# Two MLP layers on one core: the down-projection of 14 of 16 units by seven block products instead of eight

## The chip, the cores and the metric

The kernel runs on one core of one Trainium2 chip. The metric is the device time of one execution in microseconds (us). The engines have their usual names here: TensorE (PE in the rows, PEld for its weight loads), VectorE (DVE), ScalarE (ACT), GpSimd (POOL) and SyncE (SP), which starts nearly all transfers.

## What is computed

A model of two blocks on 1024 tokens of width 1024, everything in float32. The change touches only the MLP of the first block's two layers, with a hidden width of 4096:

```python
def sq_relu_mlp(h, w1, w2):
    return jnp.square(jax.nn.relu(h @ w1)) @ w2

def first_block(x, c, ...):
    c_act = jax.nn.silu(c)
    for i in range(DEPTH):                       # DEPTH = 2
        mod = c_act @ ada_w[i] + ada_b[i]
        sh1, sc1, g1, sh2, sc2, g2 = jnp.split(mod, 6, axis=-1)
        ...                                      # mixer
        h = modulate(rmsnorm(x, norm_mlp_g[i]), sh2, sc2)
        x = x + g2[:, None, :] * sq_relu_mlp(h, mlp_w1[i], mlp_w2[i])
    return rmsnorm(x, final_g)
```

## The kernel before

**Precision.** Each float32 operand of a matmul is split into a high part (a copy rounded to the fast float32 type, by ScalarE) and a low part (operand minus high part, by VectorE). A product is three matmuls: high x high, high x low, low x high. All are 128x128 by 128x512.

**Up stage.** The hidden width is cut into 16 units of 256. The first two are computed directly (`first_up`, `first_tile`). The other 14 are called pairs, p = 0 to 13, and each is one 2x2 block product with 7 block products in place of 8 (`PRODUCTS`: S1 T1, A11 B11, S2 T2, S3 T3, A12 B21, A22 T4, S4 B22). The A are blocks of the weights, S1 to S4 sums of them that GpSimd makes for every pair (`weight_sum`; S1, S2 and S4 share one buffer `S_sum`, so each must have been split before the next is made). B and T are blocks and sums of the normalised input, made once. A pair is 7 products x 4 blocks of depth x 3 = 84 matmuls. The results are joined by VectorE's five additions (`join` 0 to 4, called J0 to J4 here), which give the blocks 22, 21 and 12 of the hidden tile; block 11 is product 4's bank itself. ScalarE applies ReLU and square to the four blocks and makes their high parts (`hidden_hi`), VectorE the low parts (`hidden_lo`), SyncE stores them to HBM (`store_block`). Between these stand, after each product q, the high and low part of the next pair's weight operand q (`after(q)`, called a0 to a6).

**Order.** Every engine works through its own list in program order (`walk` calls the same steps for each engine); they meet in semaphores. In `fast`, one pair, TensorE waits before product 5 for J1 and before product 6 for J2, as the banks are used again. GpSimd's S1 for the next pair waits until a6's low part of the pair before is done.

**Modulation passes.** The vectors `mod` of layer 0's second half and of layer 1 are products of `c_act` with 1 MB pieces of `ada_w`, made by VectorE in passes of two instructions of 128x1024 (`ada`), followed after four of them by eight small column sums on TensorE and an addition (`mods`). In layer 0 twelve passes lie between the pairs 1 to 12 and sixteen in the down stage. Layer 1 has none.

**Down stage.** For each of 16 units TensorE makes 16 output tiles (8 of width x 2 halves of the tokens) with 2 x 3 matmuls each, 96 in all (`down`). VectorE multiplies each tile with the gate and adds it to X (`add_to_x`), one 128x512 instruction a tile.

## Time and profile before

| | us |
|---|---|
| median of 3 runs (2567.36 to 2568.35) | 2568.35 |
| the profiled execution, its own time | 2567.97 |
| its span | 2566.2 |
| TensorE busy | 2489.0 (97%) |
| VectorE busy | 1619.9 (63%) |
| ScalarE busy | 987.5 (38%) |
| GpSimd busy | 512.1 (20%) |
| DMA | 396.87 MB, 155 GB/s in the mean |

Busy time is a sum over instructions and says nothing of what waits for what; a row of the order in time gives start, duration, engine, line, and in brackets how long the engine stood idle before it and who released it. The line of an instruction is that of the helper that issues it. Matmuls overlap, so their distance is told by their starts.

### The profile page before, as it was taken

How to read it: one execution, taken by the hardware profiler on the slowest of the kernel's cores; microseconds unless marked ns; L12 is line 12 of the kernel's file. 1: busy time of each engine (PE TensorE's matmuls, PEld its weight loads, DVE VectorE, ACT ScalarE, POOL GpSimd, SP SyncE). 2: the span in 40 equal slices, each digit the busy share in tenths (PEclk: the TensorE clock that was granted, in tenths of full speed). 3: DMA queues.
4: the chain of work that ended last, by engine and by line, in shares of the span. 5: the costliest groups of instructions: out<-in, count | busy, mean ns of one | idle time of the engine just before them, and what ended most of it. 6: DMA issues, size and time to landing. Idle time of an engine off the chain costs nothing.

```text
span 2566.2 us, 32250 instructions
## 1 busy us (share of the span) xinstructions
PE 2489.0 (97%) x11664; PEld 2022.3 (79%) x11664; DVE 1619.9 (63%) x2414; ACT 987.5 (38%) x1622; POOL 512.1 (20%) x427
## 2 busy tenths in 40 slices
PE   8999999999999999999999999999999999999998
PEld 4577788788887888887888788888888897886677
DVE  5888777577776543347655566666652225998873
ACT  2356555200002332335665500001422125887851
...
GB/s 297 266 51 219 214 199 225 322 204 177 194 196 82 226 49 1 130 117 91 188 167 175 256 207 148 148 148 66 115 98 140 148 171 88 99 111 144 171 72 66
DMA packets 219075, 396.87 MB, mean 155 GB/s; under 512 B 59440, under 2 KB 136368, under 8 KB 218928
## 3 DMA queue, kind: packets, MB, share of 16 engines
...
## 4 chain that ended last, share of the span: by engine, by line
PE 79%; DVE 8%; POOL 4%; issue 3%; ACT 3%; DMA 2%; POOLq 0%; SPq 0%; DVEq 0%; ACTq 0%
PE banks L2329 21%; PE banks L2331 20%; PE banks L2330 20%; PE banks L2845 2%; PE banks L2863 2%; PE banks L2420 2%; DMA hidden<-slot 1%; POOL probs L1194 1%; PE banks L2630 1%; PE banks L2632 1%; PE banks L2631 1%; PE banks L2361 1%; PE banks L2832 1%; PE banks L2833 1%; DVE T L1942 1%
## 5 line engine op out<-in xcount | busy, mean ns | idle before, releaser
L2023 DVE SCALAR_TENSOR_TENSOR X<-banks,mod,X 128x512 f32<-128x512 f32 x512 | 380.1, 749 | 236.7 <-PE banks L2331 223.1
L2329 PE MATMUL banks<-Hhi,Whi 128*128 128x512 f32 x1248 | 496.3, 398 | 11.8 <-DVE U L1965 5.4
L2330 PE MATMUL banks<-Hlo,Whi 128*128 128x512 f32 x1248 | 490.0, 393 | 0.0
L2331 PE MATMUL banks<-Hhi,Wlo 128*128 128x512 f32 x1248 | 489.6, 392 | 0.0
L2329 PE MATMUL banks<-MB,Whi 128*128 128x512 f32 x1024 | 402.8, 393 | 9.1 <-DVE X L2023 8.8
L2330 PE MATMUL banks<-MB,Whi 128*128 128x512 f32 x1024 | 399.8, 390 | 0.0
L2331 PE MATMUL banks<-MB,Wlo 128*128 128x512 f32 x1024 | 399.6, 390 | 0.0
L1278 ACT ACTIVATE Whi<-stage 128x2048 fp32r<-128x2048 f32 x59 | 112.9, 1914 | 627.7 <-PE banks L2331 610.8
L2329 PEld LDWEIGHTS banks<-Hhi,Whi 128*128 128x128 f32 x1248 | 236.9, 190 | 66.8 <-issue 15.4
L2330 PEld LDWEIGHTS banks<-Hlo,Whi 128*128 128x128 f32 x1248 | 236.8, 190 | 50.9 <-issue 2.4
L2331 PEld LDWEIGHTS banks<-Hhi,Wlo 128*128 128x128 f32 x1248 | 236.8, 190 | 50.3
L2329 PEld LDWEIGHTS banks<-MB,Whi 128*128 128x128 f32 x1024 | 193.1, 189 | 52.7 <-DVE X L2023 11.9
L2331 PEld LDWEIGHTS banks<-MB,Wlo 128*128 128x128 f32 x1024 | 193.0, 188 | 40.4
L2330 PEld LDWEIGHTS banks<-MB,Whi 128*128 128x128 f32 x1024 | 193.1, 189 | 39.3
L1747 DVE TENSOR_TENSOR Wlo<-stage,Whi 128x1024 fp32r<-128x1024 f32 (+1 forms) x93 | 146.5, 1575 | 89.2 <-ACT Whi L1278 88.0
L1194 POOL TENSOR_SCALAR probs<-probs,rden 128x1024 f32<-128x1024 f32 (+2 forms) x128 | 118.6, 927 | 336.5 <-DVE rden L2272 327.0
L2277 DVE TENSOR_TENSOR PTl<-banks,PTh 128x512 fp32r<-128x512 f32 (+2 forms) x256 | 135.4, 566 | 6.8 <-ACT PTh L1660 5.7
L2329 PE MATMUL banks<-T,Whi 128*128 128x512 f32 x336 | 132.4, 394 | 3.6 <-issue 3.6
L1068 POOL TENSOR_TENSOR SUM<-SQ 128x512 f32<-128x512 f32 x8 | 10.7, 1336 | 623.9 <-ACT SQ L1294 623.9
L2845 PEld LDWEIGHTS banks<-const,probs 128*128 128x128 f32 x800 | 88.6, 140 | 56.6 <-DVE PTl L2277 22.5
L2330 PE MATMUL banks<-T,Whi 128*128 128x512 f32 x336 | 132.2, 393 | 0.0
L2331 PE MATMUL banks<-T,Wlo 128*128 128x512 f32 x336 | 131.9, 393 | 0.0
...
## 6 DMA issues: line engine op xcount, KB each, us to landing
stage<-w SPq DMA_DIRECT2D x64, 1024.0 KB, 6.0
hidden<-slot SPq DMA_DIRECT2D x112, 512.0 KB, 2.6
MB<-hidden ACTq DMA_DIRECT2D x56, 1024.0 KB, 5.6
stage<-ada_w SPq DMA_DIRECT2D x48, 1024.0 KB, 6.4
...
stage<-w_in SPq DMA_DIRECT2D x13, 1024.0 KB, 6.1
...
MB<-hidden SPq DMA_DIRECT2D x8, 1024.0 KB, 12.4
```

What stands on the lines that cost most here:

```text
L1194: nc.gpsimd.tensor_scalar(out=row, in0=row, scalar1=rden[:, u % 4:u % 4 + 1], scalar2=1.0, op0=ALU.mult, op1=ALU.mult).then_inc(probs_scal ...
L1278: nc.scalar.activation(Whi[:, T.n["w"] % 2, :], stage[:, s, :], ACT.Copy).then_inc(w_hi, 1)
L1747: ins = nc.vector.tensor_tensor(Wlo[:, w % 2, at], stage[:, u % STAGES, at], Whi[:, w % 2, at].bitcast(F32), ALU.subtract)
L1942: nc.vector.scalar_tensor_tensor(out=lo, in0=sum_place(name, k), scalar=sum_shift(l, name, k), in1=hi.bitcast(F32), op0=ALU.add, op1=ALU.s ...
L2023: nc.vector.scalar_tensor_tensor(out=X[:, k, half(hf)], in0=Dn[:, i % D_BANKS, :], scalar=gate[:, k:k + 1], in1=X[:, k, half(hf)], op0=ALU ...
L2277: nc.vector.tensor_tensor(probs_t(PTl, u, kind, first, m), TP[:, g, 0:m * P].rearrange("p (k q) -> p k q", q=P), probs_t(PTh, u, kind, fir ...
L2329: nc.tensor.matmul(out_bank, whi, xhi, start=start, stop=False, skip_group_check=onto)
L2330: nc.tensor.matmul(out_bank, whi, xlo, start=False, stop=False, skip_group_check=onto)
L2331: return nc.tensor.matmul(out_bank, wlo, xhi, start=False, stop=stop, skip_group_check=onto)
L2420: ins = nc.tensor.matmul(row_bank(cc, h), c_act[:, 2 * q + k:2 * q + k + 1], stage[:, u % STAGES, k * D + h * H:k * D + (h + 1) * H], star ...
L2845: ins = nc.tensor.transpose(TP[:, g, k * P:(k + 1) * P], PE_[:, u % 2, a:a + P], con("ident"))
L2863: ins = nc.tensor.matmul(OB[:, g % 2, :], VT[:, e, k, :], x[:, g % 2, k, :], start=k == tiles[0] and x is PTh, stop=k == tiles[-1] and x i ...
```

## The change

The 14 pairs are now multiplied in the same way in the down stage. After each pair the four sums T1, T3, T2, T4 of its hidden blocks are made by GpSimd (`sum_of_m`) during the next pair, and seven operands (B11, B21, B22 and the four T), split into high and low parts, are stored as one set per pair (`operands`, 3.67 MB) where four blocks were stored before. ScalarE and VectorE split them in `operand_of_m` and `operand_lo_of_m`. The modulation passes of the up stage move to pairs 2 to 13.

The down stage of the 14 pairs is a list of 30 tasks (`TASKS`). A task takes one of four column pairs d of the output and two neighbouring pairs j of the hidden width (one at the two ends): 7 products of 3 matmuls for each j, 42 in all, into seven banks. VectorE adds each bank to one of 28 totals in SBUF (`add_total`; ScalarE copies in tasks 1 to 3). The weight operands of a task are made during the task before: sums and four of seven low parts by GpSimd, high parts by ScalarE, the rest by VectorE, each 128x256. The operand sets are read back into a ring of three; the set for pair j = i+2 is loaded after task 2i+1. Of layer 0's sixteen passes one lies in each even task from 2 to 26 and in tasks 5, 11 and 17 (`late_pass`, after the third addition); their column sums come before tasks 7, 13, 19 and 27. At the end GpSimd joins the totals (`finish_totals`), and VectorE adds the results to X (`share_of_x`) beside the two direct units, whose 32 tiles are done as before but partly into totals.

```diff
             ("A12", "B21", "A", False), ("A22", "T4", "C", False), ("S4", "B22", "D", False))
 BLOCKS = (("22", 1, 1), ("11", 0, 0), ("21", 1, 0), ("12", 0, 1))
+RIGHT = tuple(right for _, right, _, _ in PRODUCTS)
+STORED = PAIRS - 1
+TURN = (0, PAIRS - 1) + tuple(range(1, PAIRS - 1))
+WINDOWS2 = tuple((i, tuple(j for j in (i - 1, i) if 0 <= j < PAIRS)) for i in range(PAIRS + 1))
+TASKS = tuple((d, js) for i, js in WINDOWS2 for d in ((2, 3) if i % 2 == 0 else (0, 1)))
+LATE = tuple(sorted([2 * i for i in range(1, PAIRS)] + [2 * i + 1 for i in (2, 5, 8)]))
...
+            def store_operand(l, p, name):
+                sync.wait_ge(m_lo, len(MADE) * l + MADE[p, name])
+                sync.dma_start(operands[p, RIGHT.index(name)], slot_of(name).rearrange("p a n -> p (a n)").bitcast(F32)) \
+                    .then_inc(m_stored[name][0], 16)
+
+            def load_ring(l, j):
+                for stored, per_pair in (m_stored[name] for name in ("T1", "T2", "B11", "B22")):
+                    sync.wait_ge(stored, per_pair * (STORED * l + TURN[j] + 1))
+                sync.dma_start(ring[j % 3][:].rearrange("p q a n -> p q (a n)").bitcast(F32),
+                               operands[TURN[j]].rearrange("q p n -> p q n")).then_inc(ring_in[j % 3], 16)
+
...
+            def task(T, l, t, base, a):
+
+                i = t // 2
+                if t == 0:
+                    sync.wait_ge(product_done, 7 * T.n["f"])
+                    load_ring(l, 2)
+                if a:
+                    n = LATE.index(t)
+                    reach(sync, late_done, n)
+                    sync.dma_start(stage[:, T.n["u"] % STAGES, :].rearrange("p (a n) -> p a n", a=2),
+                                   src_ada(*a)).then_inc(late_in, 16)
+                if t % 2 == 1 and 1 <= i and i + 2 < PAIRS:
+                    sync.wait_ge(*lo_of(l, t, 5))
+                    sync.wait_ge(*lo_of(l, t, 6))
...
+                    load_raw(T, l, i + 2)
+                    sync.wait_ge(task_done, 7 * (len(TASKS) * l + t + 1))
+                    load_ring(l, i + 2)
...
+            def sum_of_m(l, p, name):
+
+                g = PAIRS * l + p
+                if name == "T1":
+                    pool.wait_ge(m_square, 4 * g + 4)
+                    a, b = m_full["12"][:], m_full["11"][:]
+                elif name == "T3":
+                    pool.wait_ge(m_square, 4 * g + 4)
+                    a, b = m_full["22"][:], m_full["12"][:]
+                elif name == "T2":
+                    pool.wait_ge(t_made, 4 * g + 1)
+                    a, b = m_full["22"][:], right_sum_of_m["T1"][:]
+                else:
+                    pool.wait_ge(t_made, 4 * g + 3)
+                    a, b = m_full["21"][:], right_sum_of_m["T2"][:]
+                reach(pool, m_stored[name][0], m_stored[name][1] * (STORED * l + p))
...
             def fast(T, l, p, base, unit, last):
                 if not last:
-                    for name in ("S1", "S3", "S2", "S4"):
-                        weight_sum(T, T.n["f"] + 1, name, unit)
+                    weight_sum(T, T.n["f"] + 1, "S1", unit)
+                    weight_sum(T, T.n["f"] + 1, "S3", unit)
+                if p > 0:
+                    sum_of_m(l, p - 1, "T1")
+                    sum_of_m(l, p - 1, "T3")
+                if not last:
+                    weight_sum(T, T.n["f"] + 1, "S2", unit)
+                if p > 0:
+                    sum_of_m(l, p - 1, "T2")
+                    sum_of_m(l, p - 1, "T4")
+                if not last:
+                    weight_sum(T, T.n["f"] + 1, "S4", unit)
+                else:
+                    task_weight_sums(T, l, 0)
+
...
@@ -1477,25 +1726,74 @@
                 after(0)
                 act.wait_ge(product_done, 7 * g + 2)
                 reach(act, joined, 5 * g - 2)
-                nc.scalar.activation(U1[:], fast_bank("A", g), ACT.Copy).then_inc(first_copied, 1)
+                nc.scalar.activation(spare(base, 0), fast_bank("A", g), ACT.Copy).then_inc(first_copied, 1)
                 after(1)
+                if p > 0:
+                    operand_of_m(l, p - 1, "T3")
+                    operand_of_m(l, p - 1, "T1")
                 after(2)
-                if p < 4:
-                    first_tile(T, l, 4 + p)
+                if p < 2:
+                    first_tile(T, l, 4 + 2 * p)
                 after(3)
                 if last:
+                    task_weights_hi(T, l, 0)
+                squared_relu(T, l, p, 0)
+                operand_of_m(l, p, "B22")
+                if p > 0:
+                    operand_of_m(l, p - 1, "T2")
+                    operand_of_m(l, p - 1, "T4")
+                after(4)
+                squared_relu(T, l, p, 1)
+                operand_of_m(l, p, "B11")
+                if p < 2:
+                    first_tile(T, l, 5 + 2 * p)
+                after(5)
+                squared_relu(T, l, p, 2)
+                operand_of_m(l, p, "B21")
+                after(6)
+                squared_relu(T, l, p, 3)
...
             def fast(T, l, p, base, unit, last):
 
                 g = T.n["f"]
+                U1, U2 = spare(base, 0), spare(base, 1)
 
                 def after(q):
                     if not last:
                         operand_lo(T, g + 1, base, q)
 
                 after(0)
-                if p > 0:
-                    hidden_lo(g - 1, 3)
                 after(1)
                 dve.wait_ge(first_copied, g + 1)
-                join(g, 0, U2[:], 2, "B", U1[:])
+                join(g, 0, U2, 2, "B", U1)
                 after(2)
-                if p < 4:
-                    first_tile(T, l, 4 + p)
+                if p > 0:
+                    operand_lo_of_m(l, p - 1, "T3")
+                if p < 2:
+                    first_tile(T, l, 4 + 2 * p)
...
                 dve.wait_ge(joined, 5 * g + 1)
-                join(g, 1, U1[:], 3, "C", U2[:])
+                join(g, 1, U1, 3, "C", U2)
+                if p > 0:
+                    operand_lo_of_m(l, p - 1, "T1")
+                    dve.wait_ge(t_made, 4 * g - 1)
                 dve.wait_ge(joined, 5 * g + 2)
-                join(g, 2, m_full["22"][:], 0, "D", U1[:])
+                join(g, 2, m_full["22"][:], 0, "D", U1)
                 after(3)
                 if last:
-                    weights_lo(T, T.n["u"], T.n["w"], 0, 2)
-                hidden_lo(g, 0)
+                    for q in range(7):
+                        task_weight_lo(T, l, 0, q)
+                operand_lo_of_m(l, p, "B22")
+                if p > 0:
+                    operand_lo_of_m(l, p - 1, "T2")
+                    operand_lo_of_m(l, p - 1, "T4")
                 after(4)
                 if p == 0:
                     dve.wait_ge(f_lo, 8 * l + 4)
-                join(g, 3, m_full["21"][:], 5, "C", U2[:])
+                else:
+                    dve.wait_ge(t_made, 4 * g)
+                join(g, 3, m_full["21"][:], 5, "C", U2)
+                operand_lo_of_m(l, p, "B11")
+                if p < 2:
+                    first_tile(T, l, 5 + 2 * p)
                 after(5)
-                hidden_lo(g, 1)
-                join(g, 4, m_full["12"][:], 6, "D", U2[:])
+                join(g, 4, m_full["12"][:], 6, "D", U2)
                 after(6)
-                hidden_lo(g, 2)
-                if last:
-                    hidden_lo(g, 3)
-
...
+            def late_pass(T, l, n, cc, q):
+
+                s = T.n["u"] % STAGES
+                if q == 0:
+                    reach(dve, ada_sum, T("mod"))
+                dve.wait_ge(late_in, 16 * (n + 1))
+                if n > 0:
+                    dve.wait_ge(late_done, n)
+                if q == 0:
+                    nc.vector.tensor_scalar(out=ada_acc[:], in0=stage[:, s, 0:D], scalar1=c_act[:, 0:1], scalar2=None,
+                                            op0=ALU.mult).then_inc(ada_half, 1)
+                else:
+                    nc.vector.scalar_tensor_tensor(out=ada_acc[:], in0=stage[:, s, 0:D], scalar=c_act[:, 2 * q:2 * q + 1],
+                                                   in1=ada_acc[:], op0=ALU.mult, op1=ALU.add).then_inc(ada_half, 1)
+                dve.wait_ge(ada_half, T("ada", 1))
+                nc.vector.scalar_tensor_tensor(out=ada_acc[:], in0=stage[:, s, D:2 * D],
+                                               scalar=c_act[:, 2 * q + 1:2 * q + 2], in1=ada_acc[:], op0=ALU.mult,
+                                               op1=ALU.add).then_inc(late_done, 1)
+
...
+            def add_total(l, t, q):
+
+                d = TASKS[t][0]
+                dve.wait_ge(task_done, 7 * (len(TASKS) * l + t) + q + 1)
+                if t == 0:
+                    nc.vector.tensor_copy(total[d][q][:], PS_ALL[:, FAST_BANKS[q], :]).then_inc(task_added, 1)
+                    return
+                dve.wait_ge(*evicted(l, before_on(t), q))
+                nc.vector.tensor_tensor(total[d][q][:], PS_ALL[:, FAST_BANKS[q], :], total[d][q][:], ALU.add).then_inc(task_added, 1)
+
...
+            def task(T, l, t, base, a):
+
+                lows = [q for q in range(7) if t + 1 < len(TASKS) and not on_pool(t + 1, q)]
...
+                    return
+                for q in range(7):
+                    add_total(l, t, q)
+                    if q == 2 and a:
+                        late_pass(T, l, LATE.index(t), *a[1:])
+                    if q == 3 and t == len(TASKS) - 1:
+                        weights_lo(T, T.n["u"], T.n["w"], 0, 2)
+                    if q in (1, 3, 5) and lows:
+                        task_weight_lo(T, l, t + 1, lows[q // 2])
+
...
+            def task(T, l, t, base, a):
+
+                d, js = TASKS[t]
...
+                turns = task_turns(T.n["u"], t)
+                for q in range(7):
+                    pe.wait_ge(*lo_of(l, t, q))
+                    if t == 0:
...
+                    else:
+                        pe.wait_ge(*evicted(l, t - 1, q))
+                    for j in js:
+                        if j == 1:
+                            pe.wait_ge(m_lo, len(MADE) * l + MADE[PAIRS - 1, RIGHT[q]])
+                        else:
+                            pe.wait_ge(*ring_loaded(l, j))
+                    hi, lo = task_operand(T.n["w"], t, q)
+                    for n, j in enumerate(turns):
+                        right = ring[j % 3][:, q]
+                        ins = product(PS_ALL[:, FAST_BANKS[q], :], (hi[:, n, :], lo[:, n, :]), (right[:, 0, :], right[:, 1, :]),
+                                      n == 0, n == len(turns) - 1)
+                    ins.then_inc(task_done, 1)
+
```

GpSimd's list in one pair of layer 0's up stage, before (`S_sum` and `stage` hold weight sums; one row of S3 is `stage<-stage`), from the end of one pair to the end of the next:

```order
L1123 TENSOR_TENSOR S_sum<-stage,S_sum 128x512
L1123 TENSOR_TENSOR S_sum<-stage 128x512
L1123 TENSOR_TENSOR stage<-stage 128x4x128
L1123 TENSOR_TENSOR S_sum<-S_sum,stage 128x512
L1123 TENSOR_TENSOR S_sum<-stage,S_sum 128x512
```

and now, where `full` are the hidden blocks and `m_T` their sums T1 (88), T3 (89), T2 (90), T4 (91):

```order
L1272 TENSOR_TENSOR S_sum<-stage,S_sum 128x512
L1272 TENSOR_TENSOR S_sum<-stage 128x512
L1272 TENSOR_TENSOR stage<-stage 128x4x128
L1322 TENSOR_TENSOR m_T_88<-full_87,full_85 128x512
L1322 TENSOR_TENSOR m_T_89<-full_84,full_87 128x512
L1272 TENSOR_TENSOR S_sum<-S_sum,stage 128x512
L1322 TENSOR_TENSOR m_T_90<-full_84,m_T_88 128x512
L1322 TENSOR_TENSOR m_T_91<-full_86,m_T_90 128x512
L1272 TENSOR_TENSOR S_sum<-stage,S_sum 128x512
```

Four sums of hidden blocks have moved in, two of them ahead of S2.

ScalarE's list in such a pair, from block 22's ReLU to a6's high part, before (`Whi` are the weight operands a4, a5, a6):

```order
L1459 ACTIVATE full22_85<-full22_85 128x512
L1461 ACTIVATE full22_85<-full22_85 128x512
L1464 ACTIVATE slot22_81<-full22_85 128x512
L1440 ACTIVATE Whi_68<-stage_70 128x512
L1459 ACTIVATE full11_86<-banks 128x512
L1461 ACTIVATE full11_86<-full11_86 128x512
L1464 ACTIVATE slot11_82<-full11_86 128x512
L1440 ACTIVATE Whi_68<-stage_70 128x512
L1459 ACTIVATE full21_87<-full21_87 128x512
L1461 ACTIVATE full21_87<-full21_87 128x512
L1464 ACTIVATE slot21_83<-full21_87 128x512
L1440 ACTIVATE Whi_68<-S_sum_93 128x512
```

and the start of that list now, down to a4:

```order
L1711 ACTIVATE full22_84<-full22_84 128x512
L1713 ACTIVATE full22_84<-full22_84 128x512
L1695 ACTIVATE ring1_82<-full22_84 128x512
L1695 ACTIVATE ring1_82<-m_T2_90 128x512
L1695 ACTIVATE ring1_82<-m_T4_91 128x512
L1676 ACTIVATE Whi_68<-stage_70 128x512
```

The high parts of T2 and T4 stand ahead of a4; the rest of the list is as before, with a6 two places later.

VectorE's list in layer 0's tasks 4 and 5 (new in this form; `total` are the totals, `ada_acc` the pass, `Wlo` low parts of the next task):

```order
L2359 TENSOR_TENSOR total_111<-banks,total_111 128x512
L2359 TENSOR_TENSOR total_112<-banks,total_112 128x512
L2326 TENSOR_TENSOR Wlo<-stage,Whi 128x256
L2359 TENSOR_TENSOR total_113<-banks,total_113 128x512
L2340 SCALAR_TENSOR_TENSOR ada_acc<-stage,c_act,ada_acc 128x1024
L2343 SCALAR_TENSOR_TENSOR ada_acc<-stage,c_act,ada_acc 128x1024
L2359 TENSOR_TENSOR total_114<-banks,total_114 128x512
L2326 TENSOR_TENSOR Wlo<-stage,Whi 128x256
```

and SyncE's list for the same stretch, in which `ring` is an operand set:

```order
L988 DMA stage<-w 128x2x1024
L984 DMA ring_81<-operands 128x7x1024
L1028 DMA stage<-ada_w 128x2x1024 x2
L988 DMA stage<-w 128x2x1024
L984 DMA ring_82<-operands 128x7x1024
L1028 DMA stage<-ada_w 128x2x1024
```

The pass stands between the third and the fourth addition, and its load behind that of an operand set.

## Rows read from the trace of the kernel before

**Rows 1.** The page's first part: busy time and share of each engine.
```profile
PE 2489.0 (97%) x11664; PEld 2022.3 (79%) x11664; DVE 1619.9 (63%) x2414; ACT 987.5 (38%) x1622; POOL 512.1 (20%) x427
```
**Rows 2.** Table of stretches: length; busy PE, PEld, DVE, ACT, POOL; PEclk, DMA share, GB/s.
```profile
179.00:464.00 285.00, 274.10 (x1198) 224.85 (x1198) 208.08 (x254) 169.62 (x283) 83.78 (x52) 0.98 0.61 220
...
1191.00:1459.00 268.00, 263.95 (x1149) 217.70 (x1149) 155.19 (x227) 170.19 (x283) 74.67 (x52) 0.99 0.50 183
1459.00:1809.00 350.00, 346.71 (x1548) 286.73 (x1547) 221.40 (x286) 37.57 (x27) 0.00 (x0) 1.00 0.41 147
```
**Rows 3.** TensorE in time around layer 0's first column sums; the stretch's table row (PEclk 0.63).
```profile
280.14 1.95 PE L2350 MATMUL banks<-ones,X 128*128 128x1 f32 x16 [2.26 <-DVE Wlo L1955]
...
284.44 0.63 PE L2329 MATMUL banks<-T,Whi 128*128 128x512 f32 x1
284.87 0.63 PE L2330 MATMUL banks<-T,Whi 128*128 128x512 f32 x1
...
281.00:285.50 4.50, 4.50 (x19) 3.72 (x19) 2.73 (x3) 0.20 (x1) 2.04 (x2) 0.63 0.28 117
```
**Rows 4.** GpSimd in time, layer 1, S1 and S3 of one pair.
```profile
1326.52 1.61 POOL L1123 TENSOR_TENSOR S_sum<-stage 128x512 f32<-128x512 f32 x1 [9.59 <-DVE Wlo L1955]
1328.09 1.29 POOL L1123 TENSOR_TENSOR stage<-stage 128x512 f32<-128x512 f32 x1
```
**Rows 5.** VectorE in time, layer 1: J2; a6's low part, then a0's (A is 1326.29).
```profile
1317.65 0.69 DVE L1965 TENSOR_TENSOR full<-banks,U 128x512 f32<-128x512 f32 x1
...
1325.68 0.69 DVE L1955 TENSOR_TENSOR Wlo<-S_sum,Whi 128x512 fp32r<-128x512 f32 x1
1326.29 0.69 DVE L1971 TENSOR_TENSOR slot<-full,slot 128x512 fp32r<-128x512 f32 x1
1328.90 1.02 DVE L1955 TENSOR_TENSOR Wlo<-S_sum,Whi 128x512 fp32r<-128x512 f32 x1 [1.93 <-ACT Whi L1440]
```
**Rows 6.** ScalarE in time, layer 1: product 1's copies; first ReLU, a6, a0 between.
```profile
1311.41 0.60 ACT L1480 ACTIVATE U<-banks 128x512 f32<-128x512 f32 x1 [1.59 <-PE banks L2331]
...
1318.38 0.63 ACT L1459 ACTIVATE full<-full 128x512 f32<-128x512 f32 x1 [0.89 <-DVE full L1965]
...
1325.02 0.63 ACT L1440 ACTIVATE Whi<-S_sum 128x512 fp32r<-128x512 f32 x1
...
1328.24 0.63 ACT L1440 ACTIVATE Whi<-S_sum 128x512 fp32r<-128x512 f32 x1 [0.54 <-POOL S_sum L1123]
1330.45 0.60 ACT L1480 ACTIVATE U<-banks 128x512 f32<-128x512 f32 x1 [1.58 <-PE banks L2331]
```
**Rows 7.** GpSimd in time, layer 0, a pair with a pass.
```profile
310.08 1.60 POOL L1123 TENSOR_TENSOR S_sum<-S_sum,stage 128x512 f32<-128x512 f32 x1 [1.83 <-DVE Wlo L1955]
313.57 1.29 POOL L1123 TENSOR_TENSOR S_sum<-stage,S_sum 128x512 f32<-128x512 f32 x1 [1.89 <-DVE Wlo L1955]
...
325.02 2.27 POOL L1123 TENSOR_TENSOR stage<-stage 128x512 f32<-128x512 f32 x1
```
**Rows 8.** VectorE in time, layer 0: low part beside GpSimd, join, a6, a0 after the pass.
```profile
310.46 1.77 DVE L1955 TENSOR_TENSOR Wlo<-stage,Whi 128x512 fp32r<-128x512 f32 x1
...
313.86 0.69 DVE L1965 TENSOR_TENSOR U<-banks,U 128x512 f32<-128x512 f32 x1 [0.43 <-PE banks L2331]
...
322.62 0.69 DVE L1955 TENSOR_TENSOR Wlo<-S_sum,Whi 128x512 fp32r<-128x512 f32 x1
...
328.30 0.68 DVE L1955 TENSOR_TENSOR Wlo<-S_sum,Whi 128x512 fp32r<-128x512 f32 x1
```
**Rows 9.** Groups by form: GpSimd's additions of 1024 columns: busy, mean ns.
```profile
L1089 POOL TENSOR_TENSOR XSQ<-XSQ 128x1024 f32<-128x1024 f32 x4 | 9.4, 2350 | 10.1 <-ACT XSQ L1334 10.1
```
**Rows 10.** VectorE in time, one instruction of a pass in layer 0's down stage.
```profile
494.96 1.28 DVE L1725 SCALAR_TENSOR_TENSOR acc<-stage,c_act,acc 128x1024 f32<-128x1024 f32 x1
```
**Rows 11.** Transfers: GB/s in 40 slices of 446 to 464 us; loads in 495 to 700.
```profile
GB/s 155 437 400 200 209 319 328 282 246 218 282 419 410 382 382 391 410 428 382 437 419 428 428 428 428 401 428 382 437 428 428 428 428 428 410 419 401 419 428 428
...
stage<-w SPq DMA_DIRECT2D x10, 1024.0 KB, 4.8
```

490 lines of the change are left out of this document (356 added, 134 removed).

## The prediction

> **What bounds the kernel now.** I read the page's busy line first: TensorE is busy for 97% of the span, VectorE for 63% [rows 1]. Only the two MLPs change, so next comes the table of four stretches [rows 2]: the up stage of layer 0 (179 to 464 us) and of layer 1 (1191 to 1459), and the down stage of each (350 us). TensorE is busy for 96% of the first and for 98 to 99% of the others: 264 of 268 us in layer 1's up stage, 347 of 350 in its down stage. So TensorE's stream is the bound in both stages. Its rate is in ScalarE's copies of product 1, one per pair: 1311.41 and 1330.45 [rows 6], 19.04 us for 84 matmuls, 0.2267 us each. What the change asks of the other engines decides, because they come close to that 19.04 already.
>
> **1. Matmuls removed.** A direct unit of the down stage is 16 tiles x 2 x 3 = 96 matmuls, a unit by block products 4 x 7 x 3 = 84. 14 units x 12 x 2 layers = 336 fewer, x 0.2267 = **-76.2 us**, all on the path if TensorE stays the bound.
>
> **2. The up stage.** Each pair now also makes the four sums T1, T3, T2, T4 of its hidden blocks (GpSimd, 128x512) and splits seven operands in place of four. What matters is the circle from one pair to the next. I call A the end of the last VectorE low part of a pair (a6). GpSimd's S1 may only start after A; S2 waits for a0's low part; join 2 (J2) now waits for T2; and behind J2 ScalarE has a row of work that ends with a6's high part, then a6's low part, the next A. In order, from rows of a pair without a modulation pass:
> Before, counted from A = 1326.29 [rows 5]: S1 ends at 1.84 and S3 at 3.09 [rows 4]; a0 starts at 2.61 and is held up until 3.56 [rows 5]. The old order then needs only a low part, S2, a1, J0, a2 and J1 before J2; by the same steps its J2 would start at 7.8 and the first ReLU behind it at 8.5. The tail is 1318.38 to 1325.02, 6.64 us for 11 operations [rows 6], and 1.27 more for a6: a circle of 16.4, so there were 2.6 us to spare per pair.
> Two things are read for the new order. First, a GpSimd sum and a VectorE instruction with both inputs in SBUF take turns: the VectorE low part at 310.46 took 1.77 us in place of 0.69 because the sum of 310.08 ran, and the sum of 325.02 took 2.27 in place of 1.29 [rows 7, 8]. The one that waits goes next. A join (one input in PSUM) is not held up: 0.69 at 313.86, while the sum of 313.57 ran its usual 1.29 [rows 7, 8]. Second, the steps: 1.25 us for a sum, 0.61 for a low part or join, 0.12 + 0.66 from a sum over the high part to the low part [rows 4 to 6].
> New circle: S1 1.84, S3 3.09, a0 3.6, T1 4.8, a1 5.3, T3 6.5, S2 7.8, T2 9.1 beside the high part of a2, a2 9.6, T4 10.85, T3's low part 11.4, J1 12.0 beside S4 (12.6), T1's low part 13.1, J2 starts 13.1, first ReLU at +0.73 = 13.8. The tail has T2's and T4's high parts more: 6.64 + 2 x 0.53 = 7.7; then 0.66 + 0.61 for a6. **22.8 us a pair**, against 19.04 of TensorE, which now waits some 4 us in each pair, before product 5 (for J1). Bounds: if VectorE were served first, T4 and S4 would be behind J2 and it is 21.1; with 0.15 us more per turn, 24.
> A pair with a modulation pass (layer 0, twelve of them): the two passes push a0 from 2.61 to 5.07 behind A (323.23 to 328.30) [rows 8], with S1 and S3 between them [rows 7]; less the 0.5 that S3 held up a0 anyway, +2.0: **24.8 us**.
> Sum for layer 1: pair 0 as before, 20.4 until its A; pair 1 with its two first tiles (3 high parts and a low part in the tail) 25.3; eleven pairs x 22.8 = 250.8; the last, in which TensorE is 5.5 ahead and no a-operands are made, 13.5. 310 against 268 [rows 2]: **+42**. Layer 0: 21.3 + 25.3 + 11 x 24.8 + 2 for two rounds of column sums + 15.8 = 337, against 285: **+52**.
>
> **3. From up to down.** The first product of the down stage needs the first operand set, 3.67 MB, loaded after product 2 of the last pair, behind 3 MB of weights and 1 MB of stores. Full queues move 400 to 430 GB/s [rows 11], and a load of 1 MB alone takes 4.8: 2.5 of transfer and 2.3 fixed. 7.7/0.415 + 2.3 = 21 us after A, TensorE is there at 13.5, but the weights start at once, so about 5 to 7 of it shows; in layer 0 the loads wait for the last pass as well, 10. Before, some 3 us stood here. **+4 and +9**, bounds 0 and 25 for both.
>
> **4. The tasks, layer 1.** A task is 42 matmuls, 9.52 us. VectorE has 7 additions x 0.62 and 3 low parts of 256 columns x 0.35: 5.4. GpSimd has 8 operations of 256; from 2.35 us for 1024 and 1.29 for 512 columns [rows 9] I estimate 0.76 each, 6.1. ScalarE has 7 x 0.4. All below 9.52, and banks and operands are a task ahead. The set for two tasks later is 3.67/0.415 + 2.3 = 11.1 us, under 19.04. No loss.
>
> **5. The tasks, layer 0.** Here 16 modulation passes lie in the tasks, and the place of their loads is the second big term. SyncE waits for the end of task 2i+1 (E), starts the operand set and right behind it the pass's 1 MB. It lands at (3.67+1.05)/0.415 + 2.3 = E+13.7. VectorE asks for it after the third addition of task 2i+2, at E+4.8, and stands: additions 3 to 6 and the low parts of the next task are queued behind it. The pass is 2 x 1.28 [rows 10] and 0.7 of turns with GpSimd; addition 3 is done at E+17.6. TensorE needs that bank at 9.52 + 4.08 = E+13.6: **4.0 us** of stall. This is so at tasks 4, 6, ... 24, eleven times. After three of them (6, 12, 18) TensorE must also do the column sums before task 7, 13, 19, and waits for the whole pass: 17.0 - 9.5 = 7.3. 8 x 4.0 + 3 x 7.3 = 54. And the clock: after a gap of 2.26 us and 2 us of single-column matmuls the granted clock of the stretch is 0.63, its lower level of 1.2 GHz for part of it, and matmuls start 0.43 apart [rows 3]. That cost 1.8 us there; I take 1 in each of eleven windows. **+65**. Bounds: 0 if the pass's load does not queue behind the set; 100 at 300 GB/s with the clock falling each time.
> The row shows 400 to 430 GB/s from HBM. By the Trainium skill (SBUF — State Buffer, "Summary: rules for kernel authors") HBM to SBUF should be reckoned at about 358 GB/s; the trace does not agree, and by the page each window would lose 1.8 us more, 20 in all, an estimate from that page.
>
> **6. Ends.** GpSimd joins 28 totals into X's shares (28 sums of 1.3 us, the last 12 beside direct unit 0), VectorE has 16 additions more in two units of 21.8 us, where it had 16 x 0.75. I put 4 us per layer, **+8**, bounds 0 and 20.
>
> **Sum:** -76 + 94 + 13 + 65 + 8 = +104. The profiled execution took 2567.97 (span 2566.2), 0.4 below the median: 2568 + 104 = **2672 us**.
>
> **Rivals.** (a) *The circle is as computed, but the passes' loads are on time* (packets of several loads of a queue mixed, or a shorter set): term 5 is 0 to 10, 2612. For it: single loads land in 4.8 us. Against: everything is on one queue, in order. (b) *The circle closes in about 20 us, the passes stall*: 2568 - 76 + 15 + 13 + 65 + 8 = 2593. (c) *The other side, faster: GpSimd's sums and VectorE's low parts do not hold each other up, since they read other tiles.* Place: between A and J2. Without turns S2 ends at 6.7, T2 at 8.0, J2 starts at 10.6, and the circle is 20.2, about +15 in both layers together. It decides once the loads of term 5 are on time as well: below a mean of 21.3 us a pair the removed matmuls win; 2568 - 76 + 15 + 13 + 8 = 2528. For it: before, most sums ran undisturbed. Against: 1.77 and 2.27 in [rows 7, 8]. (d) *TensorE falls to the lower clock in each pair's gap of 4 us*: its stream would be 1.8 longer per pair; there are 4 to spare, so this alone costs nothing, but with late loads in layer 1's tasks too it ends near 2730.
>
> **Chances.** Forecast 0.55, (a) 0.17, (b) 0.08, (c) 0.12, (d) 0.08. A measurement of this kernel tells 0.2% (5 us) from no change. Faster 0.13, within 0.2% 0.03, slower 0.84. The range goes from (b) to between the forecast's upper bounds and (d), 2590 to 2725, and leaves out (c) and half of (d).
>
> **What would show it.** In the new profile: ScalarE's copies of product 1 some 22.8 us apart in layer 1 and 24.8 in layer 0 (19.04 would sink term 2); TensorE's wait for a join, one per pair; GpSimd S1, S3, T1, T3, S2, T2 in a row with VectorE's low parts lengthened; in layer 0's down stage about eleven waits of TensorE for VectorE's additions of 4 us with the modulation load as VectorE's releaser, none in layer 1, where the tasks should follow each other at 9.52; the granted clock below 1.0 around the gaps. Wrong would be: pairs at 19 us; a load of a pass that lands 5 us after its issue; or tasks of layer 1 above 10 us, which would mean a bound (the operand set, GpSimd at 256 columns) that I took as covered.

## The result and the profile after

The changed kernel took **2739.72 us** (median of 4 runs, 2738.82 to 2741.12), the kernel before 2567.86 beside it: ratio 1.0667, 95% interval 1.0654 to 1.068. It is slower by 172 us. I had forecast slower by 104, with a range up to 2725; the sign was right, the size and the range were not.

The page's first part, as in [rows 1]:

```profile
PE 2490.6 (91%) x11328; PEld 2005.9 (73%) x11328; DVE 1717.2 (63%) x2616; ACT 1127.3 (41%) x2140; POOL 1117.3 (41%) x1043
```

TensorE has 336 instructions less and yet the same busy time, mainly because matmuls at the lower clock start 0.43 us apart in place of 0.23. The table of stretches, as in [rows 2] (length; busy PE, PEld, DVE, ACT, POOL; PEclk, DMA share, GB/s): layer 0's pairs, the wait for the first operand set, the 30 tasks; then the same for layer 1.

```profile
185.40:518.40 333.00, 287.93 (x1164) 233.45 (x1164) 253.97 (x288) 182.12 (x323) 174.24 (x110) 0.91 0.60 223
518.40:531.00 12.60, 1.63 (x16) 1.57 (x15) 3.27 (x7) 5.58 (x14) 0.00 (x0) 0.70 1.03 416
531.00:907.80 376.80, 307.86 (x1241) 250.31 (x1241) 210.49 (x327) 82.46 (x224) 185.52 (x227) 0.88 0.56 213
1335.00:1638.40 303.40, 273.07 (x1128) 220.51 (x1128) 202.49 (x263) 182.68 (x324) 156.79 (x110) 0.95 0.55 206
1638.40:1650.00 11.60, 0.16 (x2) 0.07 (x1) 2.29 (x4) 4.75 (x12) 0.00 (x0) 0.70 1.03 421
1650.00:1927.80 277.80, 270.56 (x1176) 223.08 (x1176) 172.96 (x291) 82.49 (x224) 176.11 (x227) 0.98 0.60 227
```

Set against the same places of before (from the first copy of product 1 to the last matmul of the pairs, to the first of the down stage, to its end), with the removed matmuls at 38.1 us a layer, this gives the account of the spans, 2737.0 - 2566.2 = 170.8:

| | forecast | measured |
|---|---|---|
| matmuls removed | -76 | -76 |
| pairs, layer 0 / layer 1 | +52 / +42 | +54.6 / +41.9 |
| from up to down, layer 0 / 1 | +9 / +4 | +12.3 / +11.4 |
| tasks, layer 0 / 1 | +65 / 0 | +103.4 / +11.2 |
| ends, both layers | +8 | +9.4 |
| elsewhere | 0 | +2.9 |

The rows of the tasks need a word. As in the forecast, the part of before in them is 1344 matmuls at 0.2267 and, in layer 0, four rounds of column sums of 1.7. The kernel before also lost time to short waits there: its 1344th matmul of the down stage started 319.1 us behind the first in layer 0 and 310.3 in layer 1, where 311.5 and 304.8 are reckoned. Divided at that matmul, the tasks are +96 and +6, and ends and elsewhere together +25.

The term for the pairs stands within 3 us; the tasks of layer 0 hold 38 of the 67 us that were missed, those of layer 1 another 11 (31 and 6 when divided at that matmul, and then the ends hold 17). Who releases TensorE (total us, times, longest):

```profile
PE banks L2737 <- DVE spare L2263: 67.1, 24, 5.0
PE banks L2737 <- issue: 41.2, 10, 5.3
PE banks L3010 <- DVE ada_acc L2343: 24.4, 3, 8.7
PE banks L2737 <- DMA ring<-operands: 22.4, 2, 11.4
...
PE banks L2737 <- DVE Wlo L2326: 10.3, 2, 5.3
```

The first row is J1 in the pairs. "issue" stands (in eight of the ten) for the gaps in layer 0's tasks: their last wait is for an addition that ends at that very moment.

**The circle in the pairs.** VectorE and ScalarE in one pair of layer 1 (the lines answer to [rows 5, 6]; A is 1445.01, behind the low part of the last a6):

```profile
1453.51 1.05 DVE L2253 TENSOR_TENSOR Wlo<-S_sum,Whi 128x512 fp32r<-128x512 f32 x1 [2.55 <-ACT Whi L1676]
1454.48 1.77 DVE L2273 TENSOR_TENSOR ring<-m_T,ring 128x512 fp32r<-128x512 f32 x1
1456.17 0.68 DVE L2263 TENSOR_TENSOR spare<-banks,spare 128x512 f32<-128x512 f32 x1
1456.78 1.15 DVE L2273 TENSOR_TENSOR ring<-m_T,ring 128x512 fp32r<-128x512 f32 x1
1457.85 0.68 DVE L2263 TENSOR_TENSOR full<-banks,spare 128x512 f32<-128x512 f32 x1
...
1458.56 0.63 ACT L1711 ACTIVATE full<-full 128x512 f32<-128x512 f32 x1 [4.57 <-DVE full L2263]
...
1466.82 0.69 DVE L2253 TENSOR_TENSOR Wlo<-S_sum,Whi 128x512 fp32r<-128x512 f32 x1 [1.00 <-ACT Whi L1676]
```

J2 starts at A + 12.8 (forecast 13.1), the first ReLU at A + 13.5 (13.8), the next A comes at 1467.43, A + 22.4 (22.8). T3's low part (1454.48) takes 1.77 in its turns with GpSimd. The copies of product 1 are 22.38 to 22.42 us apart eight times in a row; only the first pairs and the last three differ.

**Layer 0's tasks.** SyncE's queue, TensorE and VectorE around task 4 (its first bank was full at 569.7, the task before ended at 568.3, which is E):

```profile
568.34 0.37 SPq L984 DMA_DIRECT2D ring<-operands  x1
568.76 17.34 SPq L1028 DMA_DIRECT2D stage<-ada_w  x2
```
```profile
586.40 0.77 PE L2737 MATMUL banks<-ring,Whi 128*128 128x512 f32 x1 [4.49 <-issue]
```
```profile
582.52 1.51 DVE L2340 SCALAR_TENSOR_TENSOR ada_acc<-stage,c_act,ada_acc 128x1024 f32<-128x1024 f32 x1 [9.29 <-DMA stage<-ada_w]
584.07 1.63 DVE L2343 SCALAR_TENSOR_TENSOR ada_acc<-stage,c_act,ada_acc 128x1024 f32<-128x1024 f32 x1
585.62 0.68 DVE L2359 TENSOR_TENSOR total<-banks,total 128x512 f32<-128x512 f32 x1
```

The load of the pass goes out behind the operand set ("x2" takes in the issue for task 5's pass at 585.72), VectorE stands 9.29 us for it and starts at E + 14.2, the fourth addition ends at 586.3, and there TensorE goes on.

### The profile page after: what moved, and what is told of

It reads as the page before. It is cut to its first block and busy times, and to the rows that moved or that the text cites. A ratio compares the mean times of both kernels' runs of the same rounds, so it can differ in the third digit from the quotient of the medians.

```text
span 2737.0 us, 34132 instructions
## 1 busy us (share of the span) xinstructions
PE 2490.6 (91%) x11328; PEld 2005.9 (73%) x11328; DVE 1717.2 (63%) x2616; ACT 1127.3 (41%) x2140; POOL 1117.3 (41%) x1043
## 5 line engine op out<-in xcount | busy, mean ns | idle before, releaser
L2737 PE MATMUL banks<-ring,Whi 128*128 128x512 f32 x784 | 319.4, 407 | 69.8 <-issue 37.1
L2359 DVE TENSOR_TENSOR total<-banks,total 128x512 f32<-128x512 f32 x364 | 245.6, 687 | 141.1 <-PE banks L2739 140.8
L2738 PE MATMUL banks<-ring,Whi 128*128 128x512 f32 x784 | 316.2, 403 | 0.0
L2739 PE MATMUL banks<-ring,Wlo 128*128 128x512 f32 x784 | 315.5, 402 | 0.0
L1770 ACT ACTIVATE Whi<-S_sum 128x256 fp32r<-128x256 f32 (+1 forms) x180 | 71.8, 399 | 482.1 <-PE banks L2739 436.0
L2737 PEld LDWEIGHTS banks<-ring,Whi 128*128 128x128 f32 x784 | 155.0, 198 | 107.2 <-issue 63.1
L1374 POOL TENSOR_TENSOR Wlo<-S_sum,Whi 128x256 fp32r<-128x256 f32 (+1 forms) x156 | 118.3, 758 | 252.0 <-ACT Whi L1770 252.0
L2738 PEld LDWEIGHTS banks<-ring,Whi 128*128 128x128 f32 x784 | 154.7, 197 | 32.6
L2739 PEld LDWEIGHTS banks<-ring,Wlo 128*128 128x128 f32 x784 | 153.8, 196 | 33.3
L2253 DVE TENSOR_TENSOR Wlo<-S_sum,Whi 128x512 fp32r<-128x512 f32 x84 | 82.5, 982 | 105.9 <-ACT Whi L1676 105.9
L2045 DVE TENSOR_TENSOR Wlo<-stage,Whi 128x2048 fp32r<-128x2048 f32 (+1 forms) x37 | 83.2, 2250 | 87.4 <-ACT Whi L1519 87.3
L2737 PE MATMUL banks<-T,Whi 128*128 128x512 f32 x336 | 132.9, 396 | 4.1 <-issue 4.1
## 6 DMA issues: line engine op xcount, KB each, us to landing
ring<-operands SPq DMA_DIRECT2D x26, 3584.0 KB, 11.6
```

What stands on the lines that cost most here:

```text
L1374: nc.gpsimd.tensor_tensor(lo, task_source(T.n["u"], t, q), hi.bitcast(F32), ALU.subtract).then_inc(task_pool_lo, 1)
L1770: nc.scalar.activation(task_operand(T.n["w"], t, q)[0], task_source(u, t, q), ACT.Copy).then_inc(task_hi, 1)
L2045: ins = nc.vector.tensor_tensor(Wlo[:, w % 2, at], stage[:, u % STAGES, at], Whi[:, w % 2, at].bitcast(F32), ALU.subtract)
L2253: nc.vector.tensor_tensor(columns_of(lo), operand_source(T.n["u"] % STAGES, q), columns_of(hi).bitcast(F32), ALU.subtract).then_inc(unit_d ...
L2359: nc.vector.tensor_tensor(total[d][q][:], PS_ALL[:, FAST_BANKS[q], :], total[d][q][:], ALU.add).then_inc(task_added, 1)
L2737: nc.tensor.matmul(out_bank, whi, xhi, start=start, stop=False, skip_group_check=onto)
```

## The experiments

All are versions of the changed kernel unless said otherwise. Times are medians.

### 1. The pass's load ahead of the operand set

```diff
                 if t % 2 == 1 and 1 <= i and i + 2 < PAIRS:
+                    if l == 0:
+                        load_late(T, LATE.index(t + 1))
                     sync.wait_ge(*lo_of(l, t, 5))
...
                     load_ring(l, i + 2)
```

`load_late` starts the pass's load, which the task itself now does only at 2, 5, 11, 17 and 26.

> The changed kernel with one thing altered: SyncE starts the load of the next modulation pass ahead of the load of the operand set, not behind it (for the passes of tasks 4 to 24, even ones). All else, the computation too, is unchanged. The changed kernel took 2738.8 us; its 30 tasks of layer 0 ran from 530.96 to 907.79, 376.8 us, of which 266.6 are matmuls at 0.2267. Theory (the pass's load queues behind 3.67 MB of operand set): the load lands some 5 to 6 us after its issue, the pass starts at once after the third addition, the fourth is done about 9 us into the task where TensorE wants the bank at 13.6. The eight gaps of 4.4 to 5.7 us vanish, the three of 8.2 to 9.1 before the column sums shrink to about 2, and most of the matmuls at 0.43 us with them: 376.8 becomes 285 to 295, the kernel 2650 to 2660. Rival (VectorE and GpSimd together have too much to do in a pair of tasks with a pass): VectorE is busy without a break after the third addition and TensorE waits for it all the same, 2720 to 2740. Second rival (the operand set, now 2.5 us later, is the next to be late): gaps with the set as releaser, above 2680.

**2647.77 us**, 92 less and 2 below the expected 2650 to 2660. Layer 0's tasks, table row:

```profile
527.20:813.30 286.10, 279.72 (x1241) 231.47 (x1241) 217.32 (x327) 82.62 (x224) 193.30 (x227) 0.98 0.72 280
```

376.8 became 286.1, and the clock rose from 0.88 to 0.98. The eight gaps and the three waits before column sums are gone, only the sums' own 1.7 us stay (and the wait of task 2, see experiment 7); the pass of task 4 follows the addition ahead of it without a wait. Issue to landing of a pass's load in the tasks, after and here:

```profile
stage<-ada_w SPq DMA_DIRECT2D x15, 1024.0 KB, 13.6
```
```profile
stage<-ada_w SPq DMA_DIRECT2D x15, 1024.0 KB, 6.7
```

The operand set lands at 12.4 in place of 11.6 and nobody waits for it. Both rivals fall: the same work on VectorE and GpSimd, and the same bytes, fit. The place of the load in SyncE's list was the cause of 91 of the 110 us that these tasks took above their matmuls. The edit frees the load from two things at once, the bytes of the set and SyncE's wait for the end of the task: most of these loads now go out 11 to 14 us ahead of the set (task 4: 552.10, the set 565.71), those of tasks 6, 12 and 18 only 1.1 to 1.4 us ahead, and TensorE waits at none of them. For these three the order on the queue alone was thus enough.

### 2. The loads as they were, the pass behind the seventh addition

```diff
-                    if q == 2 and a:
-                        late_pass(T, l, LATE.index(t), *a[1:])
...
+                if a:
+                    late_pass(T, l, LATE.index(t), *a[1:])
```

> The changed kernel with one thing altered: VectorE makes the modulation pass of a task behind the seventh addition and the low parts, not behind the third addition. The loads keep their order. Theory (what costs is that additions and low parts are queued behind a pass that waits for its load): additions 3 to 6 go through, the pass then stands at E+13.7 to E+17 with one task's slack before TensorE wants a bank. The eight gaps of 4.4 to 5.7 vanish with their slow matmuls (about 7 us each, 55 together); the three before column sums, where TensorE waits for the pass itself, remain at 8 to 9 us: 2680 to 2695. Rival (the work of a pass as such, 2.6 to 3.1 us of VectorE in a task, is what TensorE waits for, wherever it stands): the gaps move to the next task and the time stays at 2725 to 2745.

**2704.85 us**, 35 less; I had expected 45 to 60. The eight gaps are gone, as the theory says: it is the additions queued behind the wait that stop TensorE. But the three waits before column sums grew from 8.7, 7.9 and 7.9 us to 12.2, 11.3 and 11.2, and a fourth of 3.4 came before task 27. The first of them:

```profile
608.43 3.57 PE L3010 MATMUL banks<-ones,ada_acc 128*128 128x1 f32 x16 [12.18 <-DVE ada_acc L2343]
```

I had left them at their old size, though the pass they wait for had been moved later by my own edit.

### 3. The low parts of T3 and T1 behind J2

```diff
-                if p > 0:
-                    operand_lo_of_m(l, p - 1, "T3")
...
-                    operand_lo_of_m(l, p - 1, "T1")
                     dve.wait_ge(t_made, 4 * g - 1)
                 dve.wait_ge(joined, 5 * g + 2)
                 join(g, 2, m_full["22"][:], 0, "D", U1)
+                if p > 0:
+                    operand_lo_of_m(l, p - 1, "T3")
+                    operand_lo_of_m(l, p - 1, "T1")
```

> The changed kernel with one thing altered: in the up stage VectorE makes the low parts of T3 and T1 behind J2, not ahead of it (T3's stood ahead of J1). The changed kernel's pairs were 22.39 us apart in layer 1 and about 24.3 in layer 0, with J2 12.8 us after A. Theory (circle through GpSimd's sums and VectorE's low parts, which take turns): T2 ends 9.2 after A, J2 then starts at about 10, 2.5 to 2.8 us earlier, and with it the whole tail: 19.6 to 20 us a pair in layer 1 and 21.5 to 22 in layer 0, in all 24 x 2.6 = 60 us less, 2675 to 2690. Rival (VectorE's total work, 15 us of a pair's 22, or ScalarE's row of 14 operations up to a6 sets the distance): the low parts only move, J3 comes later by what J2 gains, and the pairs stay above 21.8 apart, 2725 to 2740.

**2682.28 us**, 57 less. One pair of layer 1, J2 and the copies of product 1 that bound it:

```profile
1459.58 0.69 DVE L2263 TENSOR_TENSOR full<-banks,spare 128x512 f32<-128x512 f32 x1
```
```profile
1451.83 0.58 ACT L1729 ACTIVATE spare<-banks 128x512 f32<-128x512 f32 x1
1471.68 0.58 ACT L1729 ACTIVATE spare<-banks 128x512 f32<-128x512 f32 x1
```

The a6 low part before it ends at 1449.35, so J2 is at A + 10.2, 2.6 earlier, and the pairs are 19.85 apart, 2.55 less. No work was taken away. VectorE's or ScalarE's total is not what sets the distance.

### 4. a6's high part right behind a5's

```diff
                 after(5)
+                after(6)
                 squared_relu(T, l, p, 2)
                 operand_of_m(l, p, "B21")
-                after(6)
                 squared_relu(T, l, p, 3)
```

> The changed kernel with one thing altered: ScalarE makes the high part of a6 right behind that of a5, ahead of block 21's ReLU, square and high part (three operations of 0.65). a6 then waits for product 6 alone. Theory (the tail from J2 to a6, 8.1 us of ScalarE, is part of the circle): A comes 1.9 us earlier, pairs 20.5 apart in layer 1 and 22.4 in layer 0, 2738.8 - 24 x 1.9 = 2693 us, between 2690 and 2705. Rival (product 6, not the row of operations, is what a6 waits for): J2 to the end of product 6 is 0.7 + 2.7, plus 5's rest; if that is above 6 us A moves by less than 0.8 us, 2720 or more.

**2716.18 us**, 24 less, half of what I expected: 1.0 us a pair in place of 1.9, and the pairs are uneven now (20.2 to 22.7). ScalarE's a6, then VectorE's last addition (J4) and its a6 low part in one pair:

```profile
1490.81 0.62 ACT L1676 ACTIVATE Whi<-S_sum 128x512 fp32r<-128x512 f32 x1
```
```profile
1491.63 0.68 DVE L2263 TENSOR_TENSOR full<-banks,spare 128x512 f32<-128x512 f32 x1
1492.23 0.68 DVE L2253 TENSOR_TENSOR Wlo<-S_sum,Whi 128x512 fp32r<-128x512 f32 x1
```

The high part is done at 1491.43, but the low part starts at 1492.23, behind J4 and with no idle time ahead of it: VectorE's own row now ends last. In the changed kernel VectorE stood 1.00 us for the high part there (the row at 1466.82 above), and this 1.00 is what could be won. The steps from A to J2 are as they were (12.96 us for 12.84), so nothing is lost behind A. I had followed only ScalarE's row and not the one beside it.

### 5. GpSimd's T sums over 8 columns

```diff
-                nc.gpsimd.tensor_tensor(right_sum_of_m[name][:], a, b, ALU.subtract).then_inc(t_made, 1)
+                nc.gpsimd.tensor_tensor(right_sum_of_m[name][:, 0:8], a[:, 0:8], b[:, 0:8], ALU.subtract).then_inc(t_made, 1)
```

> The changed kernel with GpSimd's four sums T of hidden blocks made over 8 columns in place of 512 (the rest of each sum is left out: ScalarE's high part repeats the 8 columns, VectorE's low part subtracts the high part from itself, both at full width). All waits, the stores and the order stay. Theory (the sums' time, 1.25 each and more in turns with VectorE, is part of the circle): J2 comes some 4 us earlier after A, the circle falls to about 18.5 and TensorE's 19.04 bounds layer 1; layer 0 comes to 20 to 21. 12 x 3.35 + 12 x 3.5 = 82 less: 2655 us, between 2645 and 2675. Rival (VectorE's and ScalarE's added operand work sets the distance of the pairs, not GpSimd): less than 1 us a pair, 2715 to 2740.

**2654.86 us**, 85 less, inside the expected range. The kernel leaves out 504 of each sum's 512 columns. The copies of product 1 in layer 1:

```profile
1434.17 0.58 ACT L1735 ACTIVATE spare<-banks 128x512 f32<-128x512 f32 x1
1453.05 0.58 ACT L1735 ACTIVATE spare<-banks 128x512 f32<-128x512 f32 x1
```

18.9 apart, TensorE without a gap (why 18.9 and not the 19.04 of before, no run shows). All operand work of ScalarE and VectorE was still there at full width, and all waits. So the whole loss of the pairs in layer 1 goes with the time of the four GpSimd sums on the circle: their own 1.25 us each and what VectorE's low parts lose in turns with them. The run doesn't separate these two.

### 6. Experiments 3 and 4 together

The edits are those of the two.

> The two alterations of the up stage together: the low parts of T3 and T1 behind J2, and a6's high part right behind a5's. The first alone gave 2682.3 us with pairs 19.85 apart in layer 1 and 21.1 to 22.6 in layer 0; the second alone gave 2716.2. Theory (one circle, from which both take away): layer 1 reaches 19.04, TensorE's own time, layer 0 some 20.5: 12 x 0.8 + 12 x 1.2 = 24 less than 2682, 2655 to 2665. Rival (after the first, the circle no longer goes through the tail of ScalarE but through J1 and the banks): 2678 to 2684.

**2663.87 us**, as expected: 76 less than the changed kernel, 18 less than experiment 3 alone. Layer 1's pairs are 19.23 apart, layer 0's mostly 19.8 to 22.6.

### 7. The first operand set ahead of weights and stores

```diff
-                    for j in range(3):
-                        load_raw(T, l, j)
+                    load_raw(T, l, 0)
                     sync.wait_ge(product_done, 7 * g + 3)
                     load_ring(l, 0)
+                    load_raw(T, l, 1)
+                    load_raw(T, l, 2)
                 if p > 0:
                     store_operand(l, p - 1, "T3")
                     store_operand(l, p - 1, "T1")
                 ...
```

> The changed kernel with one thing altered: in the last pair of a layer SyncE starts the first operand set (3.67 MB) behind the first of the three weight units, ahead of the other two (2 MB) and of the stores of T3 and T1, which wait for VectorE. TensorE waited 12.8 us for it in layer 0 and 11.8 in layer 1 (last matmul to first). Theory (the set lands late because of what stands ahead of it on the queue): it starts when product 2 is done, lands 3.67/0.415 + 2.3 = 11.1 later, TensorE's four other products take 10.9 and its waits: the gaps fall to 0.5 to 4 us, 2738.8 - 18 = 2720, between 2716 and 2726. Rival (the loads are limited by bandwidth, and the first tasks then wait for the weights and their sums instead): the gaps move to tasks 1 and 2 and the kernel stays above 2732.

**2731.47 us**: 8 less, between the two expectations. Layer 1, first task and task 2, after and then here:

```profile
1649.96 0.77 PE L2737 MATMUL banks<-ring,Whi 128*128 128x512 f32 x1 [11.44 <-DMA ring<-operands]
1666.37 0.77 PE L2737 MATMUL banks<-ring,Whi 128*128 128x512 f32 x1 [5.02 <-DVE Wlo L2326]
```
```profile
1639.32 0.47 PE L2737 MATMUL banks<-ring,Whi 128*128 128x512 f32 x1 [2.19 <-DMA ring<-operands]
1659.77 0.77 PE L2737 MATMUL banks<-ring,Whi 128*128 128x512 f32 x1 [10.64 <-DVE Wlo L2326]
```

The first wait fell by 9, the second grew by 6. GpSimd shows why:

```profile
1648.73 2.49 POOL L1322 TENSOR_TENSOR m_T<-full,full 128x512 f32<-128x512 f32 x2 [6.94 <-DMA operands<-ring]
```

The last pair's T sums go into the buffers whose contents are stored just before, and these stores now lay behind the loads; the weight sums and low parts of task 2 stand behind the T sums.

### 8. The same, with those stores on ScalarE's queue

```diff
                 operand_of_m(l, p, "B22")
                 ...
+                if last:
+                    store_from_act(l, p - 1, "T3", "T1")
                 after(4)
                 squared_relu(T, l, p, 1)
                 operand_of_m(l, p, "B11")
+                if last:
+                    store_from_act(l, p - 1, "T2", "T4")
```

> The changed kernel with the first operand set ahead (as in the run that did this alone: 2731.5 us), and the last pair's four stores of pair 12's T operands started by ScalarE on its own queue in place of SyncE's. In that run the gap before the set fell to 4.2 and 2.6 us, but the one before task 2 grew to 9.6 and 11.0: GpSimd's T sums of the last pair waited 6.2 us for these stores, which had come to stand behind 5.7 MB of loads. Theory (it is the order on the one queue that moved the wait): on the second queue the stores are done when block 12's square is, the sums start 6 us earlier, the gaps before task 2 fall back to about 4: 2731.5 - 12 = 2720, between 2716 and 2725. Rival (the stores are slow because the bandwidth is shared with the set, whatever the queue): the gaps before task 2 stay above 8 or that before the set grows by what they lose, 2728 or more.

**2727.05 us**, 4 less than experiment 7, 12 expected; with two runs of each, 5.1 and 3.2 us apart, the 4 us stand at the edge of what can be told. In layer 0 the wait of task 2 fell from 9.16 to 4.50, but the first grew from 2.39 to 4.61. In layer 1 the wait of task 2 fell from 10.64 to 9.04 and the first stayed (2.19 and 2.10). There GpSimd waits twice:

```profile
1637.96 2.58 POOL L1322 TENSOR_TENSOR m_T<-full,full 128x512 f32<-128x512 f32 x2 [2.95 <-DMA operands<-ring]
1643.10 2.61 POOL L1322 TENSOR_TENSOR m_T<-full,m_T 128x512 f32<-128x512 f32 x2 [2.55 <-DMA operands<-ring]
```

Layer 0 speaks for both theories in part. Layer 1 fits the rival: the waits stay above 8 us, and in this run's own stretch from 1628 to 1640 us the two queues together moved 388 GB/s at a DMA share of 1.00. That the shared rate is what is left was not tested by itself. The Trainium skill (DMA: Bandwidth & Descriptors, "Queues, rings and completion order") has SyncE's and ScalarE's queues as rings on the same 16 engines, which take turns between them; the 2.2 us that the set lost in layer 0 agree, layer 1 shows no such loss.

### 9. All together

First the edits of 1, 3, 4 and 7, then that of 8 as well.

> All four alterations in one kernel: the passes' loads ahead of the operand sets (91 us less alone), low parts of T3 and T1 behind J2 (56.5 less alone), a6's high part early, the first operand set ahead. If they add up: 2738.8 - 91 - 56.5 - 22 - 18 = 2551 us, against 2566 to 2568 before the change: ratio 0.994, between 0.990 and 0.998. Rival (what one gives the next takes away, since they meet in the same queue in layer 0): 2565 to 2590, no faster than the kernel before.

**2561.8 us**, ratio to the kernel before 0.9977 (0.9968 to 0.9986). The measured steps add: 2739.7 - 92 (experiment 1) - 75.9 (6) - 8.3 (7) = 2563.5.

> The kernel with all four alterations (2561.8 us) and the last pair's stores of pair 12's T operands on ScalarE's queue. Theory: 6 us less per layer, 2550 us, between 2546 and 2555, ratio to the kernel before 0.993. Rival (bandwidth shared): 2558 to 2563.

**2558.46 us**, ratio **0.9969** (0.9957 to 0.9981): 0.3% faster than the kernel before. It lies above the expected 2555 and in the range of the rival, the shared rate (2558 to 2563). What the second queue adds here is not shown: the two ratios, 0.9977 and 0.9969, have intervals that overlap. The table of the same stretches for this last kernel (layer 0's pairs and tasks, layer 1's; the waits for the first set lie between):

```profile
184.40:478.00 293.60, 272.60 (x1164) 221.23 (x1164) 244.37 (x288) 182.58 (x324) 171.82 (x110) 0.97 0.68 255
482.50:770.00 287.50, 279.90 (x1246) 231.84 (x1247) 219.54 (x329) 83.72 (x231) 196.07 (x228) 0.98 0.74 290
1195.00:1461.90 266.90, 261.65 (x1128) 212.91 (x1128) 195.25 (x262) 182.43 (x324) 155.62 (x111) 0.99 0.63 237
1465.00:1748.00 283.00, 273.91 (x1191) 226.00 (x1192) 176.94 (x296) 85.16 (x233) 179.54 (x229) 0.98 0.62 239
```

Of the 76 us of removed matmuls, 9 are kept. The largest remainder is in layer 0's pairs, 293.6 against 278.4.

## Why the prediction was right in sign and wrong in size

**1. Matmuls removed**: right; 336 fewer.

**2. The up stage**: right, in mechanism and size. 22.4 measured for 22.8 in layer 1, about 24.3 for 24.8 in layer 0's plain pairs, +96.5 for +94, and the steps to J2 and the first ReLU hit within 0.3 us. Experiment 5 shows the sums as the cause, 3 the low parts ahead of J2, 4 and 6 the row of ScalarE behind it (until VectorE's own row ends last, experiment 4). In layer 0 there is some luck in the sum: the two rounds of column sums cost 2.8 and 4.4 us where I had put 2 for both, and the plain pairs gave this back. Rival (c) is out: T3's low part took 1.77, not 0.69. That the one waits for the whole instruction of the other, as the Trainium skill has it (SBUF — State Buffer, "SBUF: two separate sides"), agrees with this row.

**3. From up to down**: mis-sized, +11.4 for +4 in layer 1, +12.3 for +9 in layer 0. In layer 1 the last A is 1624.23. TensorE was through at A + 14.2 (13.5 in the forecast), the set landed at A + 25.7 (21). SyncE issued the weights 1.1 after A, but the set only at A + 8.1 (1632.30), behind the stores of T3 and T1, which wait for VectorE's low parts; I had let everything follow at once. Where weights, stores and the set mix, the queue also moved less than the 415 GB/s of my sum. GB/s in 40 slices of 1618 to 1652 us, layer 1, after:

```profile
GB/s 0 419 414 410 424 405 395 0 0 366 260 294 318 342 424 414 429 414 390 198 241 337 414 410 424 419 424 400 434 414 429 414 429 419 424 414 429 414 410 434
```

The other 3 us are the "some 3 us" that I took off for before: there the first tile of the down stage followed the last product within 0.3, and the short waits come later.

**4. Layer 1's tasks**: "no loss" failed at one place. From task 2 on they run at 9.52, and GpSimd's 256-column operations take 0.76 as estimated; but task 2 itself waited 5.0 us, since it needs the last pair's T operands and its own weights at once, with GpSimd making the one after the other. I had looked at a task in the middle and not at the first three. With 3.6 us for the slow matmuls behind the two gaps and 2.4 before the direct units this is 11.2; layer 0 has the same two waits.

**5. Layer 0's tasks**: the cause was right and is shown by experiments 1 and 2; the size was not, +103 for +65. This is the step that failed most: the clock and the column sums were priced too low, and with term 3 and the "no loss" of term 4 it makes 60 of the 67 us. By its parts, each over its matmuls: the eight plain gaps came to 38 for 32, since VectorE started at E + 14.2 for 13.7 and its instructions after that were a little longer. The three places with column sums came to 35 for 22, of which 4 lay in the kernel before too (by the forecast's own terms 17.0 - 9.5 is 7.5, not 7.3, which changes nothing): I had put the wait for the pass (8.7 at the longest) but not that the sums behind it and the restart take 3.4 us at the lower clock, where they took 1.7 before. The clock: 105 matmuls started 0.43 apart in place of 0.23, 21 us, and 26 with the first and last of each slow stretch, where I put 11, having taken one short row of before [rows 3] as typical; after these longer gaps the clock stays low for 3.0 to 5.6 us. These are 30 of the 38. The wait of task 2 is 5.4 and that before the direct units 2.4, which I had put at nothing; no more than 2 us stay unresolved.
The upper end of the range had room for this term and term 3 at their bounds (2672 + 35 + 12 = 2719), and both came out there. What was missing is a bound for layer 1's tasks and for the rest of the program, which I had put at zero: 14 us by the table.
On the rate the trace stays against the Trainium skill (SBUF — State Buffer, "Summary: rules for kernel authors", about 358 GB/s from HBM): 416 and 421 GB/s in the waits for the first set.

**6. Ends**: 9.4 for 8 in the table, but this owes much to where the line is drawn: counted from the 1344th matmul, ends and elsewhere are +25. TensorE now waits 5.7 us for VectorE's `g_sq` in layer 1's direct units and 4.4 for GpSimd's `SUM` in layer 0's, which I had not followed.

**Rivals.** (a), loads on time, did not happen by itself but is experiment 1, where I had put 2612 and 2648 came. (b) fell with 22.4. (d) was half right: the clock does fall in the pairs' gaps and costs nothing there. TensorE's waits for J1 in four pairs in a row:

```profile
1457.00 0.47 PE L2737 MATMUL banks<-Hhi,Whi 128*128 128x512 f32 x1 [1.49 <-DVE spare L2263]
1479.38 0.77 PE L2737 MATMUL banks<-Hhi,Whi 128*128 128x512 f32 x1 [3.07 <-DVE spare L2263]
1501.79 0.47 PE L2737 MATMUL banks<-Hhi,Whi 128*128 128x512 f32 x1 [1.54 <-DVE spare L2263]
1524.18 0.77 PE L2737 MATMUL banks<-Hhi,Whi 128*128 128x512 f32 x1 [3.09 <-DVE spare L2263]
```

The pairs are equally long. After a wait of 3.07 the matmuls run at the lower clock (0.77 for the first), eat up slack, and the next wait is only 1.49.
